# Condition rows loaded from DRAM instead of spread by TensorE, modulation in halves, and a reordered routing step in a two-block network

### What is the reference?

```python
def modulate(h, shift, scale):
    return h * (1.0 + scale) + shift

def second_block(x, c, ...):
    c_act = jax.nn.silu(c)
    for layer in range(DEPTH):                       # DEPTH = 2
        mod = c_act @ ada_w[layer] + ada_b[layer]
        sh_m, sc_m, gt_m, sh_f, sc_f, gt_f = split(mod, 6)
        h = modulate(rms_norm(x, norm_mix_g[layer]), sh_m, sc_m)
        x = x + gt_m * hybrid_mixer(h, ...)
        h = modulate(rms_norm(x, norm_ffn_g[layer]), sh_f, sc_f)
        if layer == 0: f = swiglu_2(h, ffn_w1, ffn_w3, ffn_w2)
        else:          f = moe_swiglu(h, router_w, moe_w1, moe_w3, moe_w2)
        x = x + gt_f * f
    return rms_norm(x, final_g)

def moe_swiglu(h, router_w, w1, w3, w2):             # 8 experts, 2 for each token
    top_v, top_i = lax.top_k(h @ router_w, 2)
    probs = softmax(top_v)
    gates = sum(one_hot(top_i, 8) * probs[..., None], axis=-2)
    return sum(gates[..., e:e+1] * swiglu_2(h, w1[e], w3[e], w2[e]) for e in range(8))
```

### Which lines change?

1. In the last turn of the first block's second and fourth feed-forward networks, TensorE transposes the columns `mods` of a layer into 48 rows of 128, ScalarE copies them out, and POOL stores them in DRAM. POOL loads each condition row later, repeated over 128 partitions. TensorE's spreading products and ScalarE's copies out of them are gone.
2. `modulated` works in halves of 512 columns, and TensorE waits for a half where it waited for a tile. In other places too a wait for a whole tile becomes a wait for each half.
3. In the second normalisation of a second-block layer, two units of the next stage are split after the modulation of the first tile; before, three were split after that of the second.
4. In routing, the choice of experts, `h_hi` and `h_lo` are made tile by tile and earlier, and the gates are computed inside the first turn of the first expert.
5. In the last turn of each expert, `ht_lo` comes before a split instead of after it.

```diff
-        def row_pe(l, row, where):
+        def rows_pe(l):
             pe.wait_ge(*(yield const_v, ("mods", l)))
-            for half, b in enumerate(where):
-                yield from claim(b)
-                for m in range(4):
-                    at = l * ROWS + row * KT + 4 * half + m
-                    last = pe.matmul(banks[b][:, m * P:(m + 1) * P], mods[:, at:at + 1].broadcast_to([P, P]), ident[:, :],
-                                     start=True, stop=True)
-                last.then_inc(*mod_p.did(("row", l, row, half)))
-                taken[b] = mod_a, ("row", l, row, half)
+            yield from claim(3)
+            pe.transpose(banks[3][0:ROWS, 0:P], mods[:, l * ROWS:(l + 1) * ROWS], ident[:, :]).then_inc(*const_p.did(("rows", l)))
+            taken[3] = const_a, ("rows", l)
...
         def second_block_pe(l):
-            yield from row_pe(l, SHIFT, (0, 1))
-            yield from row_pe(l, SCALE, (2, 3))
             for tile in range(TILES):
-                pe.wait_ge(*(yield mod_v, ("h", l, tile)))
                 for half in range(2):
+                    pe.wait_ge(*(yield mod_v, ("h", l, tile, half)))
                     turn_tokens(y, range(4 * half, 4 * half + 4), tile, 4 + 2 * tile + half).then_inc(
                         *mod_p.did(("turned_h", l, tile, half)))
-            yield from row_pe(l, GATE, (1, 2))
...
-        def modulated(tile, rows, done):
...
+        def modulated(tile, loaded, done):
+            dve.wait_ge(sh_loaded, 16 * loaded)
+            dve.wait_ge(sc_loaded, 16 * loaded)
+            for half in range(2):
+                cut = slice(half * N, (half + 1) * N)
+                dve.wait_ge(*mod_v.last())
+                dve.scalar_tensor_tensor(y[:, tile, cut], x[:, tile, cut], rstd[:, tile:tile + 1], sc[:, cut],
+                                         ALU.mult, ALU.mult).then_inc(*mod_v.did())
+                dve.wait_ge(*mod_v.last())
+                dve.tensor_tensor(y[:, tile, cut], y[:, tile, cut], sh[:, cut], ALU.add).then_inc(*mod_v.did((*done, half)))
...
             for tile in range(TILES):          # second_block_dve
...
                 yield from rms_dve(("f", l), tile)
-                yield from modulated(tile, [("row", l, 3 + i, half) for i in (SHIFT, SCALE) for half in range(2)],
-                                     ("h_f", l, tile))
-                if tile == 0:
-                    for half in range(2):
-                        yield from turned_lo(mod_v, (mod_a, ("hi_f", l, 0, half)), 4 * half, 0, 2 + half, ("lo_f", l, 0, half))
-            split_lo(n + 18)
-            for half in range(2):
-                yield from turned_lo(mod_v, (mod_a, ("hi_f", l, 1, half)), 4 * half, 1, 4 + half, ("lo_f", l, 1, half))
+                modulated(tile, 2 * l + 2, ("h_f", l, tile))
+                split_lo(n + 17)
+                if (l, tile) == (DEPTH - 1, 1):
+                    yield from choice_dve(0)
+                for half in range(2):
+                    yield from turned_lo(mod_v, (mod_a, ("hi_f", l, tile, half)), 4 * half, tile, 2 + 2 * tile + half,
+                                         ("lo_f", l, tile, half))
...
         def router_dve():
...
+            yield from h_lo_dve(1)
+            yield from choice_dve(1)
+            dve.wait_ge(*(yield route_p, "ranked"))
+            route_did(dve.tensor_copy(flat(rank), banks[3][:, 0:(TILES + 1) * EXPERTS]))
+            dve.wait_ge(slots_loaded, 16)
+            slots_dve(0)
+            route_did(dve.tensor_copy(counts[:, :], rank[:, TILES, :]), "counts")
...
         def experts_dve():
...
-                    if j:
+                    if 0 < j < FF_TURNS - 1:
                         split_lo(n0 + 3 * j + 5)
...
                     dve.wait_ge(ht_hi_made, at + 1)
                     dve.tensor_tensor(ht_lo[:, :, :], bank_rows(2), ht_hi[:, :, :].bitcast(F32), ALU.subtract).then_inc(
                         ht_lo_made, 1)
+                    if j == FF_TURNS - 1:
+                        split_lo(n0 + 3 * j + 5)
+                    if j == 0 and x_of == 0:
+                        yield from gates_dve()
...
+        def load_row(dst, l, row, loaded):
+            load(dst[:, :], rows_kept[l, row * D:(row + 1) * D].partition_broadcast(P), loaded)
+
+        def store_rows(l):
+            pool.wait_ge(*(yield const_a, ("rows", l)))
+            pool.dma_start(rows_kept[l].rearrange("(r n) -> r n", n=P), mod_rows[:, :]).then_inc(rows_stored, 16)
...
+            pool.wait_ge(rows_stored, 16 * DEPTH)
+            load_row(sc, 0, SCALE, sc_loaded)
+            load_row(sh, 0, SHIFT, sh_loaded)
+            load_row(gt, 0, GATE, gt_loaded)
```

More of the change, by code:

```diff
@@ L51 @@
 ADA_TURN = 2
+ROWS_TURN = FF_TURNS - 1
 SHIFT, SCALE, GATE = 0, 1, 2
@@ L337, in build @@
         gain_loaded, gla_loaded = sem("gain_loaded"), sem("gla_loaded")
+        rows_stored, sh_loaded, sc_loaded, gt_loaded = (sem(f"{a}") for a in ("rows_stored", "sh_loaded", "sc_loaded", "gt_loaded"))
         hi_made, lo_made, unit_used = sem("hi_made"), sem("lo_made"), sem("unit_used")
@@ L440, in up @@
                     for tile in range(TILES):
-                        pe.wait_ge(*(yield x_in(tile)))
                         yield from claim(tile)
                         for u in range(2):
+                            pe.wait_ge(*(yield x_in(tile, u)))
                             if tile == 0:
@@ L448, in up @@
                                 last.then_inc(unit_used, 1)
-                            if (tile, u) == (0, 0) and between:
+                            if (tile, u) == (0, 1) and between:
                                 yield from between()
@@ L497, in feed_forward_pe @@
                 turn(j)
+                if j == ROWS_TURN and f in (1, 3):
+                    yield from rows_pe(f // 2)
             yield from down(FF_TURNS - 1)
@@ L506, in norm_pe @@
             for half in range(2):
+                yield from claim(pair[half])
                 pe.wait_ge(*(yield norm_v, (key, "x", tile, half)))
@@ L601, in mixer_1_pe @@
             for tile in range(TILES):
-                pe.wait_ge(*(yield norm_v, (("a", l), "lo", tile, 1)))
                 for u in range(2):
+                    pe.wait_ge(*(yield norm_v, (("a", l), "lo", tile, u)))
                     if tile == 0:
@@ L661, in mixer_1_pe @@
                         i = 2 * half + u
+                        if half == 0:
+                            pe.wait_ge(*(yield mix_v, ("lo_y", l, tile, u)))
                         if i == 3 and tile == 0:
@@ L755, in turned_f_pe @@
         def turned_f_pe(l, tile):
-            pe.wait_ge(*(yield mod_v, ("h_f", l, tile)))
             for half in range(2):
+                pe.wait_ge(*(yield mod_v, ("h_f", l, tile, half)))
                 yield from claim(2 + 2 * tile + half)
@@ L843, in router_pe @@
                 cut = slice(tile * P, (tile + 1) * P)
-                pe.wait_ge(*(yield mod_v, ("lo_f", l, tile, 1)))
                 yield from claim(tile)
                 for k in range(KT):
+                    if k % 4 == 0:
+                        pe.wait_ge(*(yield mod_v, ("lo_f", l, tile, k // 4)))
                     last = product(banks[tile][:, 0:EXPERTS], xt_hi[:, k, cut], xt_lo[:, k, cut],
@@ L984, in tensor_engine @@
             for l in range(DEPTH):
-                yield from feed_forward_pe(2 * l, lambda tile: (norm_v, (("c", l - 1) if l else "x", "lo", tile, 1)))
+                yield from feed_forward_pe(2 * l, lambda tile, u: (norm_v, (("c", l - 1) if l else "x", "lo", tile, u)))
                 for tile in range(TILES):
@@ L988, in tensor_engine @@
                 yield from mixer_1_pe(l)
-                yield from feed_forward_pe(2 * l + 1, lambda tile: (norm_v, (("b", l), "lo", tile, 1)))
+                yield from feed_forward_pe(2 * l + 1, lambda tile, u: (norm_v, (("b", l), "lo", tile, u)))
                 if l < DEPTH - 1:
@@ L995, in tensor_engine @@
                 if l % 2 == 0:
-                    yield from feed_forward_pe(4, lambda tile: (mod_v, ("lo_f", l, tile, 1)), lambda: after_out_pe(l))
+                    yield from feed_forward_pe(4, lambda tile, u: (mod_v, ("lo_f", l, tile, u)), lambda: after_out_pe(l))
             yield from router_pe()
@@ L1018, in bank_rows, with feed_forward_act @@
             return banks[b][:, :].rearrange("p (m t) -> p m t", t=SEQ)
-        def feed_forward_act(n0, at0, chains=()):
+        def feed_forward_act(f, chains=()):
+            n0, at0 = first["ffn", f], f * FF_TURNS
             for j in range(FF_TURNS):
@@ L1036, in feed_forward_act @@
                 act.activation(ht_hi[:, :, :], bank_rows(2), ACT.Copy).then_inc(ht_hi_made, 1)
+                if j == ROWS_TURN and f in (1, 3):
+                    act.wait_ge(*(yield const_p, ("rows", f // 2)))
+                    act.activation(mod_rows[:, :], banks[3][0:ROWS, 0:P], ACT.Copy).then_inc(*const_a.did(("rows", f // 2)))
```

(96 more changed lines are left out.)

82 lines of the change are left out of this document (24 added, 58 removed).

### What does the profiler show before the change?

One profiled execution on the slowest core, in us unless ns is written; L12 is line 12 of the kernel. 1 busy time (PEld: TensorE's weight loads), 2 busy tenths in 40 slices (PEclk: granted clock), 3 DMA queues, 4 the chain that ended last, 5 costly groups with the idle time before them and its releaser, 6 DMA issues.

```text
span 2570.2 us, 28041 instructions
## 1 busy us (share of the span) xinstructions
PE 2374.5 (92%) x11430; PEld 1979.7 (77%) x11430; DVE 1886.0 (73%) x1882; ACT 1422.2 (55%) x1440; POOL 87.8 (3%) x100
## 2 busy tenths in 40 slices
PE   7998997998998999899798998969999999999997
PEld 6887786886886887688686888868777787777875
DVE  6766746666677665666675456769999999899997
ACT  5434644343443563434464435648777777777775
POOL 0000400000000210000100001000000000000000
PEclk9998998999999999899899999979999999999999
DMA  9754335675664533675334554339898899999985
GB/s 357 281 218 155 129 142 208 266 274 200 254 270 148 178 133 132 253 294 213 108 130 149 188 180 141 131 110 332 335 348 315 322 339 333 328 327 328 346 325 197
DMA packets 82979, 605.20 MB, mean 235 GB/s; under 512 B 9344, under 2 KB 9504, under 8 KB 13072
## 3 DMA queue, kind: packets, MB, share of 16 engines
q1 hardware_dynamic: 79488, 591.50, 62.2%
q0 software_dynamic: 3344, 11.58, 1.4%
HBM read 602.00 MB, written 1.05 MB: 235 GB/s over the span
## 4 chain that ended last, share of the span: by engine, by line
PE 69%; DVE 17%; ACT 7%; DMA 4%; issue 2%; POOL 0%; SPq 0%; DVEq 0%; ACTq 0%; POOLq 0%
PE bank L422 21%; PE bank L424 21%; PE bank L423 21%; DVE w_lo L1373 8%; ACT w_hi L1012 4%; DMA raw<-in_moe_up 4%; PE bank L469 1%; PE bank L543 1%; PE bank L502 1%; PE bank L895 1%; DVE hidden L1906 1%; PE bank L685 1%; DVE xt_lo L1423 1%; DVE ht_lo L1915 1%; DVE stats L1445 0%
## 5 line engine op out<-in xcount | busy, mean ns | idle before, releaser
L1373 DVE TENSOR_TENSOR w_lo<-raw,w_hi 128x2048 fp32r<-128x2048 f32 x515 | 1177.1, 2293 | 344.6 <-ACT w_hi L1012 342.4
L1012 ACT ACTIVATE w_hi<-raw 128x2048 fp32r<-128x2048 f32 x515 | 980.9, 1911 | 264.8 <-PE bank L424 235.8
L422 PE MATMUL bank<-w_hi,xt_hi 128*128 128x512 f32 x1744 | 701.2, 402 | 39.2 <-DVE w_lo L1373 33.5
L424 PE MATMUL bank<-w_hi,xt_lo 128*128 128x512 f32 x1744 | 687.4, 394 | 1.4 <-issue 1.4
L423 PE MATMUL bank<-w_lo,xt_hi 128*128 128x512 f32 x1744 | 688.0, 394 | 0.0
L422 PEld LDWEIGHTS bank<-w_hi,xt_hi 128*128 128x128 f32 x1744 | 333.7, 191 | 108.4 <-issue 38.4
L424 PEld LDWEIGHTS bank<-w_hi,xt_lo 128*128 128x128 f32 x1744 | 332.5, 191 | 73.8 <-issue 1.8
L423 PEld LDWEIGHTS bank<-w_lo,xt_hi 128*128 128x128 f32 x1744 | 333.7, 191 | 65.7
L422 PE MATMUL bank<-w_hi,ht_hi 128*128 128x512 f32 x792 | 309.5, 391 | 20.7 <-DVE ht_lo L1915 13.2
L424 PE MATMUL bank<-w_hi,ht_lo 128*128 128x512 f32 x792 | 308.6, 390 | 0.0
L423 PE MATMUL bank<-w_lo,ht_hi 128*128 128x512 f32 x792 | 308.3, 389 | 0.0
(11 more groups left out here) (326 smaller groups left out, 2360.1 us busy)
## 6 DMA issues: line engine op xcount, KB each, us to landing
raw<-in_moe_up SPq DMA_DIRECT2D x176, 1024.0 KB, 6.8
raw<-in_ffn_up SPq DMA_DIRECT2D x88, 1024.0 KB, 8.3
raw<-in_moe_down SPq DMA_DIRECT2D x88, 1024.0 KB, 6.9
raw<-in_mix_in SPq DMA_DIRECT2D x60, 1024.0 KB, 4.9
ada_w<-in_ada SPq DMA_DIRECT2D x32, 1536.0 KB, 6.4
raw<-in_ffn_down SPq DMA_DIRECT2D x44, 1024.0 KB, 6.3
raw<-in_dense_up SPq DMA_DIRECT2D x22, 1024.0 KB, 4.9
raw<-in_mix_out SPq DMA_DIRECT2D x16, 1024.0 KB, 5.0
```

What stands on the lines that cost most here:

```text
L422: pe.matmul(dst, hi_l, hi_r, start=start, stop=False, skip_group_check=skip)
L424: return pe.matmul(dst, lo_l, hi_r, start=False, stop=stop, skip_group_check=skip)
L1012: act.activation(hi_unit(n), raw_unit(n), ACT.Copy).then_inc(hi_made, 1)
L1373: dve.tensor_tensor(lo_unit(n), raw_unit(n), hi_unit(n).bitcast(F32), ALU.subtract).then_inc(lo_made, 1)
```

### What were the times without the change?

| | before |
|---|---|
| median time, us (lowest to highest of 3 runs) | 2569.89 (2567.68 to 2571.56) |
| profiled execution: its own time, us / its span, us | 2571.55 / 2570.2 |
| busy: PE, DVE, ACT | 2374.5 (92%), 1886.0 (73%), 1422.2 (55%) |
| chain that ended last: PE, DVE, ACT, DMA | 69%, 17%, 7%, 4% |
| mean granted TensorE clock | 0.966 |

### Did it help?

Run time went down by 1.0%.

The changed kernel takes 2545.97 us (median of 4 runs, 2541.46 to 2547.74) against 2570.31 us before: 24.3 us less, a ratio of 0.990 (95% interval 0.9883 to 0.9917). Its profiled execution spans 2543.9 us against 2570.2 us.

What follows compares the result with a forecast made beforehand. TensorE, 92% busy, was taken to set the time, losing it at seams between stages. Gains priced seam by seam summed to about 35 us, of which 27 us were kept: 2543 us, likely between 2529 and 2557 us.

Steps and rivals of the forecast that it cites:

- The prediction's term here: Second normalisation, first layer: splitting after the first tile returns about 6 us of TensorE's 8.7 us wait for `w_lo`.
- the second tile's own chain: Second normalisation, first layer: it keeps the rest of the 8.7 us wait beyond the about 6 us returned.
- The term: Experts: of eight `ht_lo` waits summing to 13.2 us, about 1 us of each 1.65 goes, 8 us.
- Start of the second block: Root without row copies ahead 3.5 us, halves about 1.2 us; 5 us with the gate row's products.
- Second layer's start: Start of the second block's second layer: less stands in front of it, so 2.5 us gained.
- Routing with the modulation ahead of it: Fewer splits ahead of the second tile's remainder and earlier ranking, 11 us; halves in the modulation before, 1 us.
- The 8 us taken off: Experts: VectorE nearly as loaded as TensorE, gates and postponed split come back; about 35 us cut to 27 us.
- Halves: Halves: about 1.2 us at the second block's start, 1 us in the modulation before routing, 2 us elsewhere.
- The rows: Second block's start: without the spread rows' copies, 3.5 us off the path; loads should land before needed.
- The feared outcome: Late rows start the second block about 10 us later, early splits gain nothing: 2580 us; chance of slower 0.02.

### Why the prediction came out right

The main cause of the 24.3 us is the order of VectorE's instructions at two kinds of place, where a 2.3 us split of weights, or several, stood ahead of something that TensorE waited for.

1. In the second normalisation of a second-block layer, splitting the next stage's first units after the first tile instead of the second. Put alone into the kernel before, together with the place at which TensorE turns the second tile, this order made it 9.4 us faster (2561.02 us, ratio 0.9962, interval 0.9949 to 0.9975), with the gain in the first layer's feed-forward: 36.7 us from output projection to first turn instead of 45.6 us. Taken out of the changed kernel it cost 16.4 us, of which the trace shows 10.1 us in that stretch and 4.6 us at routing. The prediction's term here was about 6 us for the first layer. The mechanism was right and the size too small: of TensorE's 8.7 us wait for `w_lo` all went, and the second tile's own chain, which was to keep the rest, cost only two waits of 0.70 and 0.85 us.

2. In the last turn of each expert, making `ht_lo` (the remainder of the turned columns) before the split. Taking this out cost 11 us (2556.87 against 2545.97 us; 10 us when a difference ahead of the experts is taken off). The prediction said about 1 us for each of eight experts, 8 us; the waits for `ht_lo` fell by 7.8 us (13.2 to 5.4 us). Seven of them fell by about 1.1 us; the last expert has no split there, and its wait stayed at 1.5 us. The term was right, and if anything small.

The other terms:

- Start of the second block, 5 us predicted: 2.9 us came. The delay of ScalarE's root behind the row copies did vanish (root at 1231.14 us instead of 1234.77 us). TensorE began turning the first tile 4.7 us earlier, the second 4.1 us earlier, and its first product of the next stage 4.6 us earlier (1252.87 instead of 1257.45 us). Of that 1.8 us went at the output projection, where it now waits 2.8 us instead of 0.9 us, because the rows' products no longer fill that wait.
- Second layer's start, 2.5 us predicted: 2.1 us.
- Routing with the modulation ahead of it, 12 us predicted: 10.2 us at the first turn of the first expert. The split order accounts for a part of it: 4.6 us went when that order was undone in the changed kernel, and alone in the kernel before it brought 2.0 us there. No run undid the reordering of the routing step by itself; that it brought the rest is read from the traces, where TensorE's wait for the ranking fell from 6.6 to 1.5 us.
- The 8 us taken off because VectorE is loaded among the experts and "the gates and the postponed split come back there": the place was right. In the first expert's first turn VectorE ran two splits ahead of `ht_lo`, then the gates (2.9 us), then two more splits, and TensorE waited 4.3 us for the second turn's gated columns; by the third turn 4.1 us of the gain were given back. With the gates moved back into idle time of routing that wait fell to 1.4 us and the third turn came 5.2 us earlier, but the time stayed (2546.55 us). Where that gain goes among the experts is open. ScalarE then waited 28.2 us for weights to arrive instead of 12.6 us, but the runs do not make this the reason: with the split order undone it waited 25.2 us, and the 17.0 us by which the experts began later were still 17.1 us at the end.
- Halves: 1.2 us at the second block's start and 1 us at routing were in the terms above, and 2 us "elsewhere". This is the step that failed. With modulation of whole tiles the changed kernel took 2548.09 us, not distinguishable from 2545.97 us, and its trace was 0.6 us longer. In the first block, where other waits went to halves, nothing changed: 0.3 us over 1224 us, less than the 1 to 2 us that lie between executions there.
- The rows: TensorE's busy time fell by 12.7 us, but with TensorE spreading the rows again the changed kernel took 2548.34 us, a difference of 2.4 us that is within the noise; in its trace TensorE was busy for 16.4 us more (2378.2 against 2361.8 us) in a span 2.9 us longer. The prediction had rightly not counted the whole of that work. Up to the two output projections the products cost 5.4 us in that trace, where the change gained 2.9 and 2.1 us, but most of these 5.4 us were made up by the end of the span, and why is open here too.

The sum of the parts, about 35 us less 8 us, came to 2543 us against 2545.97 us measured. That closeness owes something to errors that cancel: the first layer's split order was under-counted by 2 to 3 us, the start and the halves over-counted by about 4 us. The 8 us taken off were not worked out from rows, but come close: from the first expert's first turn to the end the traces gain 2.8 us, where the order in the last turns is worth about 10 us. Of the 7 us between, only the 4.1 us of the first expert have a place.

The feared outcome, rows that land late through DRAM, did not occur, but it was close at the first use. POOL issued the store at 1224.19 us and went on at 1227.15 us when it had landed. The shift row, issued at 1227.72 us, took 7.4 us to land, so it was there at about 1235.1 us, 1.0 us before VectorE began the modulation at 1236.12 us. That is 0.3 us after the start of the reciprocal that it needs, as before (1239.73 and 1239.44 us).

The Trainium skill's page "DMA: Bandwidth & Descriptors", section "Anatomy of one DMA — SWDGE (gpsimd) path", gives about 2 us of fixed cost for a transfer that GpSimd issues. The trace is a little above it: 2.7 us from issue to landing for the 24 KB store, for which POOL waited 2.4 us.

### What carries over to other kernels?

When TensorE waits for a small result of VectorE, look at what VectorE was doing just before: a long instruction for a later stage that has begun a moment too early delays everything behind it, and it can be moved behind the small one where the later stage has slack. Work taken off a busy engine is worth only what it cost on the path; products that filled a wait leave the wait behind. Before moving work into a later stage, look at whether the engine that must do it there has idle time. And follow a gain to the end of the span before counting it: here the 11.0 us that the split order won ahead of the experts were 10.5 us at the end, but of the 5.2 us that computing the gates in routing won in the first expert only 0.7 us were left.

### What did the runs show of the hardware?

In routing TensorE's granted clock falls to the lower of its two levels, 1.2 GHz, before and after. The windows of the kernel after (stretch, its length, PE busy, PEld busy, DVE, ACT, POOL, granted clock, DMA share, GB/s):

```profile
1673.00:1683.00 10.00, 7.32 (x32) 6.55 (x32) 6.28 (x15) 3.62 (x5) 0.00 (x0) 0.50 0.29 99
1683.00:1693.00 10.00, 7.39 (x34) 7.24 (x35) 3.55 (x14) 1.40 (x3) 0.00 (x0) 0.50 0.00 1
1693.00:1703.00 10.00, 8.17 (x41) 6.73 (x41) 5.75 (x7) 7.56 (x9) 0.00 (x0) 0.97 0.32 108
```

A granted clock of 0.50 is half of 2.4 GHz. In the 10 us ahead of these TensorE was busy for 8.2 us, partly with the router's narrow products (8 columns), at a mean of 0.83. Before the change, the 10 us from 1700 us were at 0.50 too, and the stretches of 10 us around them at means of 0.67 and 0.78. The new 4.3 us wait for `hidden` in the first expert was also followed by slow products: from 1713 to 1723 us the mean clock was 0.66, and with the gates moved away it was 1.00. The next turn came 11.8 us after it (1714.77 to 1726.53 us), where the same step took 8.9 us before (1737.12 to 1745.97 us): 2.9 of the 4.1 us given back lie in that step, behind the wait.

Among the experts, between 1755 and 2455 us, the weights arrived at 334 GB/s with the DMA engines busy for 91% of the time. The Trainium skill's page "DMA: Bandwidth & Descriptors", section "Bandwidth", gives about 358 GB/s for each core when both cores of a pair are loading, and higher figures for a core alone. The trace of this kernel, which runs on one core, agrees: single slices of 17.5 us reached 372 GB/s, although the mean stayed below 358 GB/s.
